# Order of the bias tables, the modulation slabs and the filter taps in a first stage

## What was changed

In the kd part of layer 0, ScalarE no longer exponentiates tables 0 to 2 between the tiles; it only issues the loads of tables 0 and 1, behind tiles 10 and 13. The exponentials stand behind transform steps 3, 5, 7, 9, 11, 13 and 15 (tables 0 to 6), and table 7 follows behind the last step. Five slabs instead of two are multiplied in front of the taps, and the other three behind steps 1 to 3. The taps go through four PSUM banks instead of two.

```diff
-            if n >= 2:
-                pe.wait_ge(*at("tap", l, *divmod(n - 2, 16)))
-            m = pe.matmul(BANK[n % 2], lhsT=h2[...], rhs=wad[...],
+            if n >= 4:
+                pe.wait_ge(*at("tap", l, *divmod(n - 4, 16)))
+            m = pe.matmul(BANK[n % 4], lhsT=h2[...], rhs=wad[...],
...
-            for sl in range(2):
+            for sl in range(5):
                 pe_slab(slabs, 0, sl)
...
                 pe_transform(0, q)
-                if 1 <= q <= 6:
-                    pe_slab(slabs, 0, 1 + q)
+                if 1 <= q <= 3:
+                    pe_slab(slabs, 0, 4 + q)
...
-            table_load(ebt, 0, 0)
-            table_load(ebt, 0, 1)
             for t in range(16):
                 act_absk(0, t)
-                if t % 5 == 4:
-                    table_exp(ebt, 0, t // 5)
-                    if t // 5 >= 1:
-                        table_load(ebt, 0, t // 5 + 1)
+                if t in (10, 13):
+                    table_load(ebt, 0, 0 if t == 10 else 1)
...
-                if q % 3 == 1 and q < 15:
-                    h = 3 + q // 3
+                if q >= 3 and q % 2:
+                    h = (q - 3) // 2
                     table_exp(ebt, 0, h)
-                    if h + 1 < 8:
+                    if h >= 1:
                         table_load(ebt, 0, h + 1)
+            table_exp(ebt, 0, 7)
             for i in range(2):
                 act.wait_ge(*at(f"etst{i}", 0, 6 + i))
```

More of the change, by code:

```diff
@@ L431, in pe_kd @@
                 elif l == 1:
-                    pe.wait_ge(*at("tap", 0, 1, 14 + cb))
+                    pe.wait_ge(*at("tap", 0, 1, 15))
                 pe.matmul(kd_bank(l, t, cb), lhsT=h2[layer_rows(l), t * 128:(t + 1) * 128],
@@ L454, in pe_tap @@
                 pe.wait_ge(*at("kd", l, 15, 1))
-            if n >= 2:
-                pe.wait_ge(*at("tap", l, *divmod(n - 2, 16)))
-            m = pe.matmul(BANK[n % 2], lhsT=h2[layer_rows(l), t * 128:(t + 1) * 128], rhs=wad[layer_rows(l), which, :],
+            if n >= 4:
+                pe.wait_ge(*at("tap", l, *divmod(n - 4, 16)))
+            m = pe.matmul(BANK[n % 4], lhsT=h2[layer_rows(l), t * 128:(t + 1) * 128], rhs=wad[layer_rows(l), which, :],
                           start=True, stop=(t >= 8))
             if t < 8:
-                m = pe.matmul(BANK[n % 2], lhsT=zc[layer_rows(l), which * 2 + (t > 0), :], rhs=wb[layer_rows(l), :],
+                m = pe.matmul(BANK[n % 4], lhsT=zc[layer_rows(l), which * 2 + (t > 0), :], rhs=wb[layer_rows(l), :],
                               start=False, stop=True)
@@ L524, in pe_prologue @@
                         nd += 1
+                if q == 7:
+                    pe.wait_ge(*at("tap", 1, 1, 15))
                 if q >= 7 and (q - 7) % 4 == 0:
@@ L653, in dve_tap @@
             dve.tensor_tensor(out=dst[:, t, :].rearrange("p (h c) -> p h c", h=2),
-                              in0=BANK[n % 2].rearrange("p (h c) -> p h c", h=2), in1=decay_at(t),
+                              in0=BANK[n % 4].rearrange("p (h c) -> p h c", h=2), in1=decay_at(t),
                               op=ALU.mult).then_inc(*sig("tap", l, which, t))
```

## The program it belongs to

```python
h = jnp.sin(f1_freq * (z @ f1_w + f1_b))
h = jnp.sin(f2_freq * (h @ f2_w + f2_b))
k = (h @ f3_w).reshape(L, HY_DIRS, HY_ORDER, HY_WIDTH)
k = k * decay[:, None, None, :]
k = k / (jnp.sum(jnp.abs(k), axis=0, keepdims=True) + 1e-6)   # both layers; then transformed
...
m = jax.nn.silu(cond) @ w_mod + b_mod                          # modulation, 6 vectors
...
p = softmax(concat([s_nb + bias, s_ctx]))                      # the kernel multiplies by exp(bias)
```

## The kernel as it stood

| stretch, us from the start | length | PE busy | DVE busy | ACT busy | PE clock | DMA share |
|---|---|---|---|---|---|---|
| 41 to 66, kd of layer 0 | 25 | 17.65 | 13.02 | 15.72 | 0.50 | 1.14 |
| 66 to 93, kd of layer 0 | 27 | 12.15 | 8.78 | 14.80 | 0.50 | 1.03 |
| 93 to 109, reciprocal | 16 | 5.04 | 12.05 | 0.10 | 0.50 | 0.37 |
| 109 to 151, taps and steps 0 to 3 | 42 | 35.80 | 19.83 | 7.83 | 0.76 | 0.47 |
| 151 to 213, steps 4 to 9 with kd of layer 1 | 62 | 51.20 | 22.69 | 33.19 | 0.86 | 0.75 |
| 213 to 252, steps 10 to 15, taps of layer 1 | 39 | 30.54 | 19.80 | 12.83 | 0.83 | 0.78 |
| 252 to 293, steps of layer 1 | 41 | 37.15 | 24.12 | 11.33 | 0.95 | 0.36 |
| 293 to 345, steps and first norm | 52 | 35.23 | 35.29 | 37.98 | 0.90 | 0.61 |

### One profiled run, no edit

How to read it: one execution, slowest core, us unless ns; L and a number is a source line. 1 busy time by engine, 2 the same in 40 slices (tenths; PEclk the granted TensorE clock), 3 DMA queues, 4 the chain that set the end, 5 groups by cost and what they waited for, 6 DMA issues and landing times.

```text
span 2465.0 us, 37979 instructions; the slowest of 8 cores (2433.2 to 2465.0 us)
## 1 busy us (share of the span) xinstructions
PE 2078.1 (84%) x12464; PEld 1041.6 (42%) x12464; DVE 1041.0 (42%) x1670; ACT 938.2 (38%) x1528; POOL 773.0 (31%) x762
## 2 busy tenths in 40 slices
PE   4588878687858788899999969788677789999999
PEld 1132354454434433344444445444345334444444
DVE  4534653344557943112130443545587451221303
ACT  3244357567621026222212457777401162112020
POOL 1023437151025613333424016150055304233250
PEclk8588989798979999999999979999889999999999
DMA  9668344927165560867671035141374602222213
GB/s 195 144 201 268 118 119 120 142 73 134 27 164 156 167 94 10 131 110 139 108 145 18 1 64 119 52 119 45 90 227 147 102 1 35 35 42 40 40 18 137
DMA packets 207891, 252.39 MB, mean 102 GB/s; under 512 B 11158, under 2 KB 160951, under 8 KB 206263
## 3 DMA queue, kind: packets, MB, share of 16 engines
q0 software_dynamic: 105056, 75.32, 22.8%
q1 hardware_dynamic: 98040, 143.20, 18.9%
q10 hardware_dynamic: 4608, 31.46, 3.8%
HBM read 267.58 MB, written 57.67 MB: 132 GB/s over the span
## 4 chain that ended last, share of the span: by engine, by line
PE 64%; DMA 9%; ACT 8%; DVE 8%; issue 7%; POOL 2%; SPq 1%; POOLq 1%; ACTq 0%; DVEq 0%
PE ps L1707 17%; PE ps L1722 16%; PE ps L927 4%; PE ps L480 4%; PE ps L1694 4%; PE ps L1331 4%; DMA slab<-w_mod 3%; PE ps L942 2%; PE ps L1448 2%; DMA oddt<-oddt 1%; ACT hT L350 1%; PE ps L1086 1%; DMA sl<-w_mod 1%; PE ps L805 1%; PE ps L1071 1%
## 5 line engine op out<-in xcount | busy, mean ns | idle before, releaser
L1782 DVE SCALAR_TENSOR_TENSOR xT<-ps,modv,xT 128x512 f32<-128x512 f32 x256 | 192.1, 751 | 680.0 <-PE ps L1722 680.0
L1707 PE MATMUL ps<-hT,wr 128*128 128x512 bf16 x2048 | 449.5, 381 | 17.5 <-ACT rl L1750 17.5
L1722 PE MATMUL ps<-yT,wr 128*128 128x512 bf16 x2048 | 447.5, 380 | 0.0
L1821 POOL TENSOR_TENSOR yT<-rl 128x512 bf16<-128x512 bf16 x256 | 265.1, 1038 | 316.2 <-ACT rl L1750 315.9
L1750 ACT ACTIVATE rl<-ps 128x512 bf16<-128x512 f32 x256 | 152.3, 597 | 495.3 <-PE ps L1707 484.4
L1707 PEld LDWEIGHTS ps<-hT,wr 128*128 128x128 bf16 x2048 | 200.3, 98 | 260.3 <-issue 24.7
L1722 PEld LDWEIGHTS ps<-yT,wr 128*128 128x128 bf16 x2048 | 199.9, 98 | 240.7 <-issue 3.0
L1167 ACT ACTIVATE PT<-ps 128x576 bf16<-128x576 f32 (+7 forms) x256 | 156.3, 638 | 28.3 <-PE ps L1086 25.7
L1187 DVE TENSOR_TENSOR PT<-PT,ebt 128x576 bf16<-128x576 bf16 (+7 forms) x256 | 112.5, 448 | 116.6 <-ACT PT L1167 114.0
L927 PE MATMUL ps<-hT,wnext 128*128 128x512 bf16 x512 | 125.2, 389 | 6.7 <-ACTq L225 4.6
L1694 PE MATMUL ps<-yT,wo 128*128 128x512 bf16 x512 | 116.1, 389 | 15.8 <-POOLq L225 15.8
(11 more groups left out here) (181 smaller groups left out, 2959.4 us busy)
## 6 DMA issues: line engine op xcount, KB each, us to landing
fr<-fwdE SPq DMA_DIRECT2D x64, 256.0 KB, 4.7
kb<-khat SPq DMA_DIRECT2D x64, 256.0 KB, 4.1
fr<-invE SPq DMA_DIRECT2D x64, 256.0 KB, 4.3
wr<-w_up POOLq DMA_DIRECT2D x16, 1024.0 KB, 11.7
wr<-w_down POOLq DMA_DIRECT2D x16, 1024.0 KB, 11.8
ebx<-biasbank ACTq DMA_DIRECT2D x16, 960.0 KB, 10.0
etab<-ebx ACTq DMA_DIRECT2D x16, 960.0 KB, 8.3
ebt<-etab SPq DMA_DIRECT2D x16, 960.0 KB, 5.3
```

Of the source, the lines that this page charges most:

```text
L1707: m = pe.matmul(BANK[n % 4], lhsT=ring[r % 4][:, k, (fc % 4) * 128:(fc % 4 + 1) * 128], rhs=hT[:, k, blk(b)], start=(k == 0), stop=(k == 7))
L1722: m = pe.matmul(BANK[n % 4], lhsT=ring[r % 4][:, fc, (dc % 4) * 128:(dc % 4 + 1) * 128], rhs=actT[:, fc, blk(b)], start=(fc == 0), stop=(f ...
L1782: dve.scalar_tensor_tensor(out=xT[:, dc, blk(b)], in0=BANK[n % 4], scalar=modv[:, l, 40 + dc:41 + dc], in1=xT[:, dc, blk(b)], op0=ALU.mult ...
L1821: pool.tensor_tensor(out=actT[:, fc, blk(b)], in0=rl[n % 2][:, :], in1=rl[n % 2][:, :], op=ALU.mult).then_inc(*sig("sqr", l, fg, n))
```

## Measured

The kernel now needs 0.7% less time.

The kernel with the change took 0.993 of the time of the kernel before (95% interval 0.9901 to 0.9959), 10 to 24 us less, with 17 us in the middle. It took 2449.29 and 2449.78 us; in some runs of the kernels one die or both ran at a lower clock, and the times and ratios given here leave those runs out.

What follows compares the result with a forecast made beforehand. The prediction took ScalarE, with three tables' loads and exponentials, to bound layer 0's kd part. Its terms, 25 + 8 + 1.5 - 18 - 3, gave about 13 us less: 2454 us, range 2438 to 2467.

Steps and rivals of the forecast that it cites:

- The kd part: Layer 0's kd part: without the tables 1.57 us a tile on VectorE's cycle with ScalarE, about 25 us off the path.
- "follow": In layer 0's kd part: ScalarE, with table loads and exponentials, is the bound, and the matmuls and VectorE follow it.
- The slabs: Five slabs fit into the reciprocal behind layer 0's kd part; three fewer among the steps give about 1.5 us.
- The four banks: Taps: waits such as VectorE's 0.51 us go, mostly in six groups, a little in two rows of 16; 8 us gained.
- More exponentials among the kd steps of layer 1: Kd steps of layer 1: the exponentials moved there cost about 3 us.
- The give-back behind step 9: Tables 4 to 7 take 13 to 16 us each, delaying evictions; 21 us, some 3 hidden, so 18 us lost.
- the way to the other side: Tables' loads and stores, crowded with x loads, take 16 us instead of 10 to 12: 22 us added, ending at 2476.

## Afterwards

### Why the prediction was right in its direction and its sum, and wrong in its terms

The measured outcome, 0.993 of the time before, has two causes. The first is that four PSUM banks in place of two took TensorE's waits for VectorE out of the parts that hold taps (the matmuls and multiplies that make the filter values): 14.5 us of the first stage. With the new banks and slabs alone the kernel took 0.9953 of the time (0.9925 to 0.998). The second is that three loads and exponentials of bias tables left the kd part of layer 0 (the first pass over the 16 filter tiles). It ended 20.4 us earlier on the mean of the eight cores (71.2 against 91.6 us), but most of that was given back behind the transform's step 9. With the tables' new schedule alone the kernel took 0.9963 (0.9942 to 0.9985). Each of the two gains is clear of zero, and the whole kernel's intervals are too wide to rank them. In the first stage the banks gained more. On the six cores whose granted clock was undisturbed in all four profiles, the pooling part, which follows the first stage, began 17.2 us earlier with banks and slabs alone, 11.0 us with the tables alone, and 20.1 us with both, so on top of the banks the tables' move brought only 2.9 us.

The forecast was 2454 us and about 13 us less; the kernel took 2449.3 and 2449.8 us, 17 us less by the ratio. The terms missed on both sides and the misses partly cancelled, so the nearness of the sum is in part luck.

- The kd part: forecast 1.57 us for each tile and about 25 us less. The tables did leave the path, but a tile takes 1.94 us, and the gain was 20.4 us. The step that failed is that the matmuls and VectorE "follow" ScalarE once the tables are gone: in the kernel before, ScalarE's table work left TensorE time to catch up, and its own pace was hidden. Without the tables TensorE has four matmuls of 0.48 us for each tile at a granted clock of 0.50, is busy for 30.47 of 32 us, and sets the pace. The four times 0.48 us stood in the trace of before (two pairs of 0.97 us between two exponentials).
- The slabs: forecast that five fit into the wait for the reciprocal and that three fewer among the steps give 1.5 us. They fit, the part stayed at 11.5 us. But with the slabs and banks changed and the tables' old order, steps 4 to 9 took 52.6 us as before. There TensorE waits in each step for VectorE and ScalarE with the kd work of layer 1, and a slab of 0.54 us seems to have lain within that wait. The gain of this term was nothing that can be seen.
- The four banks: forecast 8 us, mostly from the taps between steps. With banks and slabs changed alone, the four parts that hold taps were 14.5 us shorter: 2.4 and 2.7 us in the two rows of 16 taps, 5.4 us in steps 0 to 3 and 4.0 us in steps 0 to 7 of layer 1. The term was mis-sized, with little more than half of its value forecast: the two rows count for more than "a little", and the taps between the steps brought more too. With two banks VectorE took 1.53 us for a pair of taps; with four it took 0.61 us for each.
- More exponentials among the kd steps of layer 1: forecast 3 us, measured 1.4 (steps 4 to 9 from 52.6 to 54.0 us).
- The give-back behind step 9: forecast 18 us, from 13 to 16 us for each of tables 4 to 7. The mechanism was right, load and exponential in a row with the evictions behind them. Four tables took 53.25 us on the slowest core, inside the forecast 52 to 60 (four times 13 to 16 us would be 52 to 64). The store of table 7 took 3.96 us instead of 8 to 9.6. The kernel with the change is longer than the one with the new banks and slabs and the tables' old schedule by 9.8 us in steps 10 to 15, 1.1 in the taps of layer 1 and 3.5 in its steps 0 to 7, 14.4 us in all. Part of it is a cost that the forecast had no term for: TensorE's granted clock was at half for 16.2 us of steps 10 to 15 against 5.8 before, as it fell in the stalls. With the loads of tables 4 to 7 cut to 64 columns, 12.6 us came back, which shows that the loads (their order and their bytes together) are this cost and not the exponentials. Part of a load's time is the store of 960 KB issued 0.42 us ahead of it on the same queue: with the loads cut to 16 KB they still took 11.1 and 3.6 us, beside stores of 10.8 and 3.9.
- The forecast took the cost for one of order alone, and named crowding of the DMA engines only as the way to the other side. Both are in it. With each load issued in front of the exponential before it, ScalarE's waits for table loads fell from 22.0 to 3.1 us, but its waits for the filters' stores rose from 1.4 to 16.6 us (9.4 before the change), and steps 10 to 15 fell from 38.7 to 36.5 us only. With the x rows issued three steps earlier in the kernel with the change, the same steps fell to 33.6 us. The way to the other side (loads of 16 us, 2476 us) did not come: one load took 13.8 us, the next three 7.2 to 8.7.

The sum of the measured terms at the pooling part is 20.4 + 14.5 - 1.4 - 14.4 = 19.1 us, as measured there on the mean of the eight cores; two of its terms are from six cores. The forecast's were 25 + 8 + 1.5 - 18 - 3 = 13.5.

What stays open: the whole kernel is not measured finely enough to say what of the 19.1 us is lost behind the stage (the interval is 10 to 24 us), and the parts of the slabs and of the banks were told apart by place, not by a run of their own. Each kernel's parts come from one execution: the end of kd, which the banks and slabs don't touch, lay 0.8 us apart in two of them (2.3 us on cores 0 to 5), so the 2.9 us of the tables' move on top of the banks are rough.

### What to carry to other kernels

- When a wait is taken off one engine's path, price the part by every engine's own work at the clock that it has there. The next bound may be hidden behind the wait, as TensorE's 1.94 us for each tile was behind three tables.
- Work moved into another stretch must be priced there as a chain: with two buffers and the load issued behind the exponential, a table costs store, load and exponential in a row, 11 to 18 us, however idle the engine looks. Issuing the load first turned that into a wait for other transfers; only with those moved as well did the stretch lose 6.5 us.
- Extra PSUM banks pay where a producer and a consumer of about the same speed alternate, in long rows as well as in short bursts between longer matmul groups: 14.5 us here.

### What the runs showed of the hardware

TensorE stayed at half clock while it was busy. In the kernel after, from 42 to 68 us, it was busy for 25.1 to 26.0 of 26 us on each of the eight cores, and the granted clock was 0.50, the level of 1.2 GHz; on the slowest core it was so from 41 to 73 us. The Trainium skill says in "TensorE: Matmul & The Clock Gate", section "Part 1: The HAM clock gate (the "warmup" mystery)", that "the default state is throttled, and activity releases the throttle". Here 26 us of nearly unbroken matmuls did not release it on any core, so the measurement decides. On cores 0 and 7 it was at full for 3.4 us from 69.6 and 71.5 us, at the end of the part, and then at half again. Half of these matmuls use 64 rows of the array and half use 128. In the 64-row taps of layer 0 on the slowest core, too, the matmuls kept the duration of half clock, and it changed only in the first steps of the transform (3.57 us for eight matmuls of 128 rows, then 2.27 us). Why the clock stayed low remains open.

A store of 256 KB took 17.23 us in the chain of waits where tables, x rows and filter stores ran together, against a median of 3.0 us for the same stores over the first stage of the kernel before. An x row of 1 MB had been issued 6.6 us ahead of it on the same queue, SyncE's. With the x rows issued three steps earlier, ScalarE's waits for such stores fell from 16.6 to 4.9 us.

A load of 16 KB took 11.1 us because a store of 960 KB (10.8 us) had been issued 0.41 us ahead of it on ScalarE's queue. How long the small transfer took was set by the large one ahead of it.
